# Order of weight splits on ScalarE and VectorE at both ends of a chain of experts

## The diff under test

At the start, the split of unit 3 goes ahead of the first expert's rows on both engines, and the splits of units 0 to 2 of the second round (expert 1) go ahead of the second expert's rows, on VectorE also ahead of the first expert's gated values. The loop over units of that round then starts at 3, which takes its first pass on VectorE out of the loop over experts. At the end, the halves of the last gated values are made behind the first of the last four splits, not ahead of them, and a dummy square root stands behind the last but one result.

```diff
             pick_out(0)
+            act.wait_ge(S["xr_lo"], NR)
+            high_first(3)
             evac_x(0)
-            act.wait_ge(S["xr_lo"], NR)
-            for c in range(3, 8):
+            for c in range(4, 8):
                 if c == 7:
                     silu(4)
                     pick_out(1)
                 high_first(c)
+            for c in range(3):
+                high(1, c)
             evac_x(1)
 
             def moe(e, second, last):
 
-                for c in range(MOE_CH):
+                for c in range(3 if second else 0, MOE_CH):
...
             moe(E - 1, False, True)
-            hidt_high(E - 1, hidt_end)
             for c in range(4):
                 high(E, c)
-                if c == 3:
-                    ye_out(E - 2, E * MOE_CH - 4, 3072)
+                if c == 0:
+                    hidt_high(E - 1, hidt_end)
+            ye_out(E - 2, E * MOE_CH - 4, 3072)
+            nc.scalar.activation(warm[:, 2:3], ones[:, 0:1], ACT.Sqrt).then_inc(S["rms1_warm"], 1)
             ye_out(E - 1, E * MOE_CH, 1536)
...
             low_first(2)
-            split_x(0)
             dve.wait_ge(h_saved[0], 32)
             dve.wait_ge(h_saved[1], 16)
             dve.wait_ge(S["rows_landed"], 32)
-            for c in range(3, 8):
+            low_first(3)
+            split_x(0)
+            for c in range(4, 8):
                 low_first(c)
+            for c in range(3):
+                low(1, c)
             gated(8, BANKS)
             split_x(1)
 
-            def moe(e, last):
-
-                for c in range(MOE_CH):
+            def moe(e, second, last):
+
+                for c in range(3 if second else 0, MOE_CH):
                     low(e, c)
...
-            with dve.Fori(1, E - 1) as e:
-                moe(e, False)
-            moe(E - 1, True)
-            hidt_low(E - 1, hidt_end)
+            moe(1, True, False)
+            with dve.Fori(2, E - 1) as e:
+                moe(e, False, False)
+            moe(E - 1, False, True)
             for c in range(4):
                 low(E, c)
+                if c == 0:
+                    hidt_low(E - 1, hidt_end)
```

## What the kernel has to compute

```python
def expert_choice_moe(xn, w_router, w_gate, w_up, w_down):
    cap = EC_CAPACITY * T // N_EXPERTS                      # 66
    aff = jax.nn.softmax(xn @ w_router, axis=-1)
    gate, idx = lax.top_k(jnp.swapaxes(aff, 1, 2), cap)
    xe = xn[bidx, idx]
    hid = silu(xe @ w_gate) * (xe @ w_up)                   # 66 x 2048 per expert
    ye = (hid @ w_down) * gate[..., None]
    return jnp.zeros_like(xn).at[bidx, idx].add(ye)
# out = rms_norm(h + expert_choice_moe(rms_norm(h)))[:, N_META:]
```

## Baseline

| | |
|---|---|
| time, median of 3 runs | 1776.96 us (1776.81 to 1778.31) |
| profiled execution, its own time and span | 1777.41 us, span 1775.6 us |
| busy share of the span: PE, DVE, ACT, POOL | 86%, 74%, 57%, 16% |
| read from HBM, and mean rate | 464.78 MB, 268 GB/s with the writes |
| DMA engines' busy share and rate, 860 to 900 us | 1.00, 426 to 430 GB/s |
| the same, 1700 to 1720 us | 1.00, 428 to 429 GB/s |
| split of one unit, mean: ACT high half, DVE rest | 3.62 us, 4.46 us |

### One profiled run, no edit

How to read it: one execution, slowest core, us unless ns; L and a number is a source line. 1 busy time by engine, 2 the same in 40 slices (tenths; PEclk the granted TensorE clock), 3 DMA queues, 4 the chain that set the end, 5 groups by cost and what they waited for, 6 DMA issues and landing times.

```text
span 1775.6 us, 44903 instructions
## 1 busy us (share of the span) xinstructions
PE 1535.4 (86%) x20486; PEld 1194.8 (67%) x20486; DVE 1309.7 (74%) x790; ACT 1019.0 (57%) x649; POOL 285.8 (16%) x140
## 2 busy tenths in 40 slices
PE   5989989999999999966888988798779878978875
PEld 3756756877688888766676767576757665766552
DVE  6856756833443234376999999999999999999983
ACT  4432432331233232366887777777787787787773
POOL 2233233100000100332074001100110111011100
PEclk9999999999999999978999989899899989989987
DMA  9300402230019341347999999999999999999993
GB/s 319 119 1 16 157 25 72 72 95 24 1 69 335 108 133 48 130 164 287 417 427 415 429 424 422 423 429 422 424 422 430 423 422 423 429 422 423 422 409 108
DMA packets 81428, 476.69 MB, mean 268 GB/s; under 512 B 5222, under 2 KB 50792, under 8 KB 56009
## 3 DMA queue, kind: packets, MB, share of 16 engines
q1 hardware_dynamic: 78829, 470.31, 65.2%
q0 software_dynamic: 1968, 4.92, 1.4%
q10 hardware_dynamic: 556, 0.32, 0.1%
HBM read 464.78 MB, written 10.75 MB: 268 GB/s over the span
## 4 chain that ended last, share of the span: by engine, by line
PE 35%; DMA 31%; DVE 17%; ACT 9%; issue 7%; POOL 1%; SPq 0%; ACTq 0%; DVEq 0%; POOLq 0%
PE ps_all L1336 24%; DMA slot<-in_w_exp_down 15%; DMA slot<-in_w_exp_gate 12%; DVE wl L1271 10%; ACT wh L826 6%; PE ps_all L1359 3%; DMA slot<-in_w_exp_up 2%; PE ps_all L1465 2%; PE ps_all L1503 1%; DVE wsp L905 1%; PE ps_all L1417 1%; DMA h_rows<-ye,tok 1%; ACT wsp L575 1%; PE ps_all L1680 1%; DVE tmz L1046 1%
## 5 line engine op out<-in xcount | busy, mean ns | idle before, releaser
L1271 DVE SCALAR_TENSOR_TENSOR wl<-slot,wh 128x4096 f16<-128x4096 f32 x184 | 815.2, 4459 | 51.9 <-ACT wh L826 51.6
L826 ACT ACTIVATE wh<-slot 128x4096 f16<-128x4096 f32 x184 | 664.1, 3616 | 181.7 <-DMA slot<-in_w_exp_down 66.6
L1680 PE MATMUL ps_all<-xcur,wl 128*128 128x66 f16 x4096 | 414.1, 197 | 140.6 <-ACT hid L834 107.8
L1680 PEld LDWEIGHTS ps_all<-xcur,wl 128*128 128x128 f16 x4096 | 394.5, 102 | 142.9 <-ACT hid L834 106.8
L1681 PE MATMUL ps_all<-xcur,wh 128*128 128x66 f16 x4096 | 413.6, 198 | 2.7 <-issue 2.6
L1682 PE MATMUL ps_all<-xcur,wh 128*128 128x66 f16 x4096 | 413.3, 200 | 1.5 <-issue 1.5
L1681 PEld LDWEIGHTS ps_all<-xcur,wh 128*128 128x128 f16 x4096 | 394.7, 100 | 4.7 <-issue 4.5
L1682 PEld LDWEIGHTS ps_all<-xcur,wh 128*128 128x128 f16 x4096 | 394.7, 100 | 2.9 <-issue 2.9
L1336 PE MATMUL ps_all<-xnt,wsp 128*128 128x272 f16 (+1 forms) x2688 | 309.5, 277 | 2.1 <-POOL xnt L478 1.8
L1336 PEld LDWEIGHTS ps_all<-xnt,wsp 128*128 128x128 f16 x2688 | 262.7, 98 | 47.9 <-issue 3.8
L548 POOL DMA_INDIRECT h_rows<-ye,tok x16 | 104.7, 6544 | 796.8 <-ACT ye L843 796.8
(11 more groups left out here) (267 smaller groups left out, 1650.7 us busy)
## 6 DMA issues: line engine op xcount, KB each, us to landing
slot<-in_w_exp_gate SPq DMA_DIRECT2D x64, 2048.0 KB, 21.0
slot<-in_w_exp_up SPq DMA_DIRECT2D x64, 2048.0 KB, 21.2
slot<-in_w_exp_down SPq DMA_DIRECT2D x64, 2048.0 KB, 21.3
raw<-in_w_in SPq DMA_DIRECT2D x32, 1024.0 KB, 6.0
raw<-in_w_ret_out SPq DMA_DIRECT2D x4, 1024.0 KB, 11.8
raw<-in_w_hy_out SPq DMA_DIRECT2D x4, 1024.0 KB, 8.2
raw<-in_w_o SPq DMA_DIRECT2D x4, 1024.0 KB, 5.0
win_t<-in_c_win SPq DMA_DIRECT2D x2, 1280.0 KB, 7.7
```

The costliest lines, as they stand in the source:

```text
L826: nc.scalar.activation(wh[c % RING][:, :], slot[(c + 2) % SLOTS][:, :], ACT.Copy, scale=W_S).then_inc(S["w_hi"], 1)
L1271: nc.vector.scalar_tensor_tensor(wl[c % RING][:, :], slot[(c + 2) % SLOTS][:, :], W_S, wh[c % RING][:, :], ALU.mult, ALU.subtract).then_in ...
L1680: nc.tensor.matmul(dst, lo, xcur[:, k, 0, :], start=k == 0 and t % TIL == 0, stop=False, skip_group_check=True)
```

## A guess before measuring

From the second expert on, full DMA engines on the weight stream bound the kernel, VectorE following at 4.4 us a unit. 1777.0 - 11.2 (head, 12.7 - 1.5) - 4.7 (tail) = 1761.1 us; expected 1761 us, range 1755 to 1768.

## Timing with the edit

Run time went down by 0.98%.

The changed kernel takes 1760.28 us (median of 4 runs, 1759.25 to 1760.88) against 1777.63 us before (1776.81 to 1778.61): 17.4 us less, ratio 0.9902, 95% interval 0.9884 to 0.9919. The span of the profiled execution went from 1775.6 to 1759.1 us. The bytes moved are the same, 476.69 MB, and so are the engines' busy times (VectorE 1309.7 and 1308.9 us, TensorE 1535.4 and 1534.2 us): what went is time in which engines waited.

What follows compares the result with a forecast made beforehand.

Steps and rivals of the forecast that it cites:

- The head: 12.7 us of empty DMA time, all of it won: Seam behind the first expert: three splits (13.1 us) fill the gap where the DMA engines lose 12.7 us.
- TensorE loses nothing by the late gated values: Second expert's start: gated values come near 830 us, but TensorE has no split weights before 836 us, so no loss.
- the prediction's way to the other side: Seam: late gated values hold TensorE, the ring drains again; head gain lost, 1.5 and some 6 us more; slower 0.04.
- The front costs 1.5 us: Before the first expert's rows: fourth split ends near 790.4 us, so TensorE and units behind start about 1.5 us later.
- The tail: 3.4 us by the order: At the tail: VectorE's waits of 1.15 and 2.25 us go, the last down product starts 3.4 us earlier.
- The tail: nothing from the clock: Last down product: the prediction gave no clock term; its 4.7 us tail held only the order and the table load.
- The table load: 1.28 us in full: Between the last rows and the final norm: the 1.28 us load moves to where ScalarE waits.

## Afterwards

### Why the prediction came close, and where its terms missed

In this section the head is the stretch from the step in which VectorE writes the experts' gate column (near 781 us) to the last split ahead of the last gated values (1715.57 us before), the tail is what follows, and the seam is the passage from the first expert to the second.

The main cause of the 17.4 us (1760.28 against 1777.63 us) is that the DMA engines no longer run empty behind the first expert. Before, VectorE made no split from 816.0 to 831.9 us; a slot is loaded again only behind its split, so 12.8 of the 20 us that begin 40 us behind the gate column found the DMA engines empty. With the three splits moved into this stretch their share there is 0.99, and as they are full from 80 us behind the gate column to 1681 us in both kernels (share 1.01), the end of the weights moves too. The three splits moved without anything else took 12.8 us off the time (1764.6 against 1777.4 us), 11.1 us of it in the head. With the full change made, but the loads held until the second expert's rows were split, the kernel took 1765.1 us, and 6.1 of the 10.0 us that the head had gained were lost again, though up to the second expert's gated values the engines' own work was only 1.1 us later.

- **The head: 12.7 us of empty DMA time, all of it won.** Right for the seam: in its 20 us the empty time fell from 12.8 to 0.2 us.
- **TensorE loses nothing by the late gated values.** Right: the gated values came at 831.1 us where they came at 822.0 us, and TensorE, which had waited for split weights until 836.6 us before, began the second expert's units at 833.6 us. The stalls of the prediction's way to the other side, near 1781 us, did not come.
- **The front costs 1.5 us.** The delay was sized too small. Counted from the gate column, putting the fourth split ahead of the first rows delayed them and TensorE's start by 1.7 us. But TensorE's first unit ended 2.4 us later (the fifth high half, which waits for it, began at 796.66 us and not at 794.41 us), as its granted clock stayed at 0.50 until past 796 us; before, it had risen by 794 us. From 4 to 26 us behind the gate column the DMA engines were empty for 10.0 us (1.4 + 8.5) where they were empty for 7.4 us (2.5 + 4.9): 2.6 us. Another 1.0 us appeared as small holes 60 to 80 us behind the gate column. The head gave 10.0 us, not 11.2. How much of the time the front move costs stayed open: the head is 1.1 us longer with it than with the three splits alone moved, which is within the scatter of single executions.
- **The tail: 3.4 us by the order.** Right: the last down product (hidden values times down weights) begins 3.5 us earlier against the last split.
- **The tail: nothing from the clock.** This term was left out. TensorE waited some 4 us ahead of the last product before. Its granted clock fell to 0.50 (1.2 GHz) in this wait and rose again only about 5 us into the product, which took 23.5 us. With the wait cut to 0.6 us the clock stayed at 1.00 (2.4 GHz), and the product took 21.0 us. Filling the old wait with products that nothing reads, with the order left as it was, gave nearly the same, 21.1 us, in one execution.
- **The table load: 1.28 us in full.** Too large. From the last expert's result to the end three kernels with the load on the path took 21.8, 21.7 and 21.7 us, three with the load moved 21.5, 21.0 and 20.7 us: 0.2 to 1.1 us. ScalarE came to a block of rows before it had landed (0.68 us of waiting in the changed kernel). The Trainium skill, "ScalarE: Activation LUTs", section "What ACT_TABLE_LOAD costs", gives 1283 ns for the load, and with a drain some 2.66 us for a switch of table sets; the trace agrees on the load, 1.28 us, and shows no drain beside it: in the kernel before, the step ahead of the load ends 0.02 us before it, and the square root begins 1.29 us after the load begins. The measurement decides here.

Predicted were 11.2 + 4.7 = 15.9 us; the two profiles show 10.0 + 6.3 = 16.3 us, and the medians 17.4 us. That the sum came within 1 us of the measured time is in part luck: the head came out 1.2 us short of its forecast and the table load 1.0 us short, while the clock, which the prediction left out, gave 2.5 us.

### What to carry to other kernels

Where a stream of loads is the limit, look for the windows in which it runs empty, and ask which engine's step frees the next buffer; steps that free buffers go ahead of steps that nobody is waiting for yet. Here the gain was about the empty time that the stream lost, and it went again, for the greater part, when the loads were held back. A pause of TensorE costs more than its own length where the granted clock falls in it, so look at the clock behind each pause that a change shortens or makes.

### What the runs showed of the hardware

The head's length differs between executions of the same head, and one of them shows a part that TensorE's granted clock has in it. In the kernel with the tail alone changed, TensorE paused for 2.6 us ahead of gathering the second expert's rows, where it had paused for 1.8 us before; why is not shown. Its granted clock fell from 1.00 to 0.50 (2.4 to 1.2 GHz) in this pause, at about 825 us; in the kernel before it stayed at 1.00 until the gather was done. From TensorE's start on the gather to ScalarE's first step on the rows it took 4.3 us instead of 3.0 us, and the rows were ready 2.0 us later against the gate column. The 20 us that begin 40 us behind the gate column in this kernel (us, busy time and count of PE, PEld, DVE, ACT and POOL, granted clock, DMA share, GB/s):

```profile
821.53:841.53 20.00, 8.99 (x145) 7.54 (x142) 9.37 (x7) 11.43 (x6) 1.72 (x1) 0.58 0.26 98
```

The kernel before has a clock of 0.74 and a DMA share of 0.36 there. So the DMA engines were empty for 14.8 us instead of 12.8 us, and the head grew by 2.2 us, while from 120 to 900 us behind the gate column both kernels moved 424 GB/s.
